# Expert layer of a two-layer trunk: gate and up columns in groups of 1024, scatter and gather at other places, down rows and h in another order

## The chip, the cores and the metric

One core of one Trainium2 chip runs the whole program. The metric is the device time of one execution in microseconds. The profile shows one such execution, with the engines TensorE (PE, with its weight loads as PEld), VectorE (DVE), ScalarE (ACT), GpSimd (POOL) and the queue that issues the weight transfers (SP).

## The reference, cut to what matters

The trunk has two layers on 256 tokens of 1024 values, everything in f32. The change lies in the last sub-layer, a mixture of eight experts, of which each token uses two:

```python
def swiglu(u, w_gate, w_up, w_down):
    return (jax.nn.silu(u @ w_gate) * (u @ w_up)) @ w_down

for e in range(N_EXPERTS):          # 8; w_gate, w_up: 1024 x 3584, w_down: 3584 x 1024
    y = y + combine[:, e:e + 1] * swiglu(t, w_gate[e], w_up[e], w_down[e])
```

`combine` holds, for each token, the softmax weights of its two best experts and zeros for the other six.

## The kernel before, in words

**Precision.** Every weight w is split into w_hi (rounded to the matmul type, by ScalarE, L524) and w_lo = w - w_hi (by VectorE, L1285), and so is every activation. A product is three matmuls into one PSUM bank: hi x w_hi, hi x w_lo, lo x w_hi (`three_passes`, L838 to L840). The activations are the stationary operand, 512 columns of weights stream.

**Weights.** They come in parts of 1 MB, 2048 words in each of the 128 partitions. SP issues one DMA for a part as soon as one of six raw slots is free, which is when VectorE has made the low half of the part six before it (L447). ScalarE then waits for the raw part and for one of four split buffers, which TensorE frees at the end of the part four before it; VectorE follows. A gate or up part holds four blocks of 128 rows by 512 columns, so runs of 2 KB; a down part two blocks of 128 whole rows, so runs of 4 KB in two places. An expert has 42 parts, 14 of each kind, of 12 matmuls each.

**One expert.** Only the tokens that chose it are worked on, up to 128. A gather (L1158, two halves of 512 values) multiplies x by a selection matrix; ScalarE adds scale and shift (L763, L769) and VectorE makes the low half (L1714). Then seven groups of 512 columns: gate into GATE_B, silu by ScalarE (L787), up into UP_B, multiplication by VectorE (L1734) gives h. h is turned by four transposes into TURN_B (L886), copied by ScalarE (hf_hi, L664) and differenced by VectorE (hf_lo, L1522), and 512 rows of down are accumulated into two banks, Y_B[0] and Y_B[1].

**The order on TensorE** (L1223 on): gate g, turn of h of group g-1, up g, down g-1. Behind groups 2 and 4 stands a gather for the next expert. Behind the last turn stands the scatter of the expert before: four pairs of matmuls (L1170, L1171) with the matrix `put` spread its output to the tokens, into two banks in turn, and VectorE adds each to y, weighted (L1706); the third pair waits for the first addition. Only then comes the last down product. Behind it ScalarE and VectorE split the output (ye_hi L801, ye_lo L1748) for the next expert's scatter.

**The order on ScalarE and VectorE** is written out as well. Splits are woven between the small operations by `ahead_in_pair(r, unit, more)`: before it goes on, the engine has split all parts up to `more` behind the end of `unit`. An engine that waits holds up all that stands behind it. Four passes of a loop do a pair of experts each; the last pass of ScalarE and VectorE is written out behind it.

Of the kernel before, what the change touches and what calls it, by code (L numbers as in the profile page):

```python
# [25 lines left out]
ALU = mybir.AluOpType  # L26
ACT = mybir.ActivationFunctionType
# [8 lines left out]
P = 128  # L36
# [4 lines left out]
W = 512  # L41
# [21 lines left out]
EGROUPS = D_FFE // W  # L63
ADA_UNITS = 6 * D // W
PARTS_PER_EXPERT = 6 * EGROUPS
# [42 lines left out]
def expert_units():  # L108

    s = [("gate", 0), ("up", 0)]  # L110
    for g in range(1, EGROUPS):
        s += [("gate", g), ("up", g), ("down", g - 1)]
    return s + [("down", EGROUPS - 1)]


EXPERT_UNITS = expert_units()

EXPERT_END = {u: 2 * i + 1 for i, u in enumerate(EXPERT_UNITS)}


def trunk_kernel(nc, x, c, positions, ada_w, ada_b, ln_g, ln_b, attn_w_in, attn_w_out, rec_w_in,
                 rec_lb_logits, rec_norm_w, rec_w_out, ffn_w_gate, ffn_w_up, ffn_w_down, router_w,
                 moe_w_gate, moe_w_up, moe_w_down, out):
    with ExitStack() as ctx:
# [62 lines left out]
        Y_B = bank[4:8]  # L187

# [17 lines left out]
        ks_t = tok[:, :, D:2 * D]  # L206
        intra = flat_d[:, 0:2 * SEQ].rearrange("p (b s) -> p b s", b=2)
# [92 lines left out]
        def raw_source(unit, h, e=None):  # L300

            kind, a = unit
            if e is not None:
                if kind == "down":
                    w = moe_w_down[0].rearrange("e (k p) n -> p e k n", p=P)
                    src = w[:, bass.ds(e, 1), 4 * a + 2 * h:4 * a + 2 * h + 2, :]
                else:
                    w = (moe_w_gate if kind == "gate" else moe_w_up)[0].rearrange("e (k p) n -> p e k n", p=P)
                    src = w[:, bass.ds(e, 1), 4 * h:4 * h + 4, a * W:(a + 1) * W]
                return src.rearrange("p e k n -> p (e k) n"), PART  # L310
            if kind == "down":
                lo = FGROUPS[a][0] + 2 * h * P
                return ffn_w_down[0, lo:lo + 2 * P, :].rearrange("(k p) n -> p k n", p=P), PART
# [54 lines left out]
        def expert_used(p, pr, i):  # L368

            r, j = divmod(i, PARTS_PER_EXPERT)  # L370
            (kind, g), h = EXPERT_UNITS[j // 2], j % 2
            if h == 0:
                return firsts_used, pr * PARTS_PER_EXPERT + (
                    FIRSTS0 + p * NE * PARTS_PER_EXPERT // 2 + i // 2 + 1)
            return moe_sems[p][EXPERT_DONE[kind]], pr * (2 * EGROUPS) + (r * EGROUPS + g + 1)
# [8 lines left out]
        class Splits:  # L384
# [24 lines left out]
            def ahead_in_pair(self, r, unit, more=3):  # L409


                stop = r * PARTS_PER_EXPERT + EXPERT_END[unit] + more
# [10 lines left out]
        def _(sp):  # L423
# [15 lines left out]
            def expert_weights(p):  # L439
                with sp.Fori(0, NE) as e:  # L440
                    for j in range(PARTS_PER_EXPERT):
# [3 lines left out]
                        src, n = raw_source(EXPERT_UNITS[j // 2], j % 2, e)  # L445
# [62 lines left out]
        def _(act):  # L508
# [246 lines left out]
            def experts(p):  # L755
# [22 lines left out]
                def pair_of_experts(pr, final):  # L778
                    splits.start_pair(p, pr, final)
                    for r in range(2):  # L780
                        for g in range(EGROUPS):

                            step = r * EGROUPS + g
                            done = pr * (2 * EGROUPS) + step
                            splits.ahead_in_pair(r, ("gate", g))
                            act.wait_ge(me["gate_full"], done + 1)
                            act.activation(h_t[:, step % 2, :], GATE_B[:], ACT.Silu).then_inc(me["silu_ready"], 1)  # L787
                            if g >= 1:
                                turned_hi(done, W, me["hturn_full"], me["hf_hi_ready"])
                            if g in (2, 4):  # L790

                                half = g // 2 - 1
                                splits.ahead_in_pair(r, ("down", g - 1))
                                gathered(pr * 4 + (2 * r + 2 + half + 1), half, (r + 1) % 2)
                        splits.ahead_in_pair(r, ("down", EGROUPS - 2))
                        turned_hi(pr * (2 * EGROUPS) + (r + 1) * EGROUPS, W, me["hturn_full"], me["hf_hi_ready"])
                        splits.ahead_in_pair(r, ("down", EGROUPS - 1))
# [988 lines left out]
```

## Time and profile before

| | |
|---|---|
| time, median of 3 runs | 1674.21 us (1672.21 to 1674.58) |
| the profiled execution | 1666.73 us, span 1664.9 us, mean TensorE clock 0.962 |
| busy | PE 1514.9 us (91%), DVE 1327.5 (80%), ACT 1007.1 (60%), POOL 3.6 |
| expert stage | from about 633 us (first gate product) to 1644 us (last addition) |
| DMA | 482.67 MB, mean 290 GB/s over the span |

Busy time of TensorE counts the whole way of a matmul through the array; matmuls overlap, so the pace is read from one start to the next. A row of the timeline gives start, time, engine, line, operation, what it writes and reads, and how many instructions were merged; in brackets stands the idle time of the engine before it and what ended it.

### The profile page before, as it was taken

Reading aid. Unit: us, or ns where it says so; the run is one execution under the profiler, and the core shown is the slowest. Engines: PE = TensorE matmul, PEld = TensorE weight load, DVE = VectorE, ACT = ScalarE, POOL = GpSimd, SP = SyncE. Lnnn points to the kernel's source line nnn. Section 1 sums busy time; section 2 is a strip of 40 time slices with the busy share of each in tenths; the row PEclk is TensorE's granted clock in tenths of the full one; section 3 lists DMA queues with packets and bytes.
Section 4 is the critical chain, followed back from the end, with each engine's and each line's share of the span. In section 5 each row is a group of like instructions: output and inputs, shape, how many; then the busy total and the mean of one; then the engine's idle time right before and its main releaser. Section 6 shows DMA issues by size and latency. Waiting matters only on the chain.

```text
span 1664.9 us, 19316 instructions
## 1 busy us (share of the span) xinstructions
PE 1514.9 (91%) x7077; PEld 1249.1 (75%) x7077; DVE 1327.5 (80%) x1215; ACT 1007.1 (60%) x917; POOL 3.6 (0%) x33
## 2 busy tenths in 40 slices
PE   2896799997798779999999999999999999999993
PEld 2684678886676667887887887887887887887882
DVE  6876778776866576888888888888888888888885
ACT  1545433333547337776777777777776776776771
POOL 0000000000000000000000000000000000000000
PEclk9999899998898878999999999999999999999997
DMA  9892588876655135999999999999999999999970
GB/s 352 298 319 72 173 296 303 301 239 225 211 193 177 52 101 206 360 362 336 360 363 332 361 362 339 361 359 333 367 356 336 363 358 334 353 362 335 370 290 27
DMA packets 211964, 482.67 MB, mean 290 GB/s; under 512 B 8812, under 2 KB 10892, under 8 KB 211876
## 3 DMA queue, kind: packets, MB, share of 16 engines
q1 hardware_dynamic: 209124, 476.15, 78.9%
q10 hardware_dynamic: 2752, 5.28, 1.0%
q8 instruction: 64, 1.05, 0.2%
q14 instruction: 24, 0.20, 0.0%
HBM read 480.35 MB, written 1.05 MB: 289 GB/s over the span
## 4 chain that ended last, share of the span: by engine, by line
PE 79%; DVE 12%; ACT 5%; issue 2%; DMA 1%; SPq 0%; DVEq 0%; ACTq 0%
PE bank L838 24%; PE bank L840 23%; PE bank L839 23%; DVE w_lo L1285 3%; DVE y_t L1305 3%; PE bank L886 2%; PE bank L1158 2%; ACT w_hi L532 1%; ACT big_a L557 1%; ACT w_hi L524 1%; DMA raw<-in_ada_w 1%; PE bank L1170 1%; DVE x_t L1398 0%; PE bank L1137 0%; DVE y_t L1706 0%
## 5 line engine op out<-in xcount | busy, mean ns | idle before, releaser
L1285 DVE TENSOR_TENSOR w_lo<-raw,w_hi 128x2048 fp32r<-128x2048 f32 (+1 forms) x407 | 917.1, 2277 | 115.5 <-ACT w_hi L524 85.6
L524 ACT ACTIVATE w_hi<-raw 128x2048 fp32r<-128x2048 f32 x336 | 641.8, 1918 | 181.8 <-PE bank L840 180.2
L838 PE MATMUL bank<-w_hi,l_hi 128*128 128x512 f32 (+1 forms) x1376 | 549.4, 399 | 17.5 <-DVE w_lo L1285 9.4
L840 PE MATMUL bank<-w_hi,l_lo 128*128 128x512 f32 (+1 forms) x1376 | 538.3, 391 | 0.0
L839 PE MATMUL bank<-w_lo,l_hi 128*128 128x512 f32 (+1 forms) x1376 | 538.1, 391 | 0.0
L838 PEld LDWEIGHTS bank<-w_hi,l_hi 128*128 128x128 f32 x1376 | 262.8, 191 | 72.3 <-issue 15.8
L840 PEld LDWEIGHTS bank<-w_hi,l_lo 128*128 128x128 f32 x1376 | 262.2, 191 | 55.0
L839 PEld LDWEIGHTS bank<-w_lo,l_hi 128*128 128x128 f32 x1376 | 263.3, 191 | 50.9 <-issue 0.2
L838 PE MATMUL bank<-w_hi,hf_hi 128*128 128x512 f32 x536 | 208.9, 390 | 0.0
L840 PE MATMUL bank<-w_hi,hf_lo 128*128 128x512 f32 x536 | 208.7, 389 | 0.0
L839 PE MATMUL bank<-w_lo,hf_hi 128*128 128x512 f32 x536 | 208.7, 389 | 0.0
L532 ACT ACTIVATE w_hi<-raw 128x2048 fp32r<-128x2048 f32 (+1 forms) x71 | 130.9, 1863 | 52.7 <-PE bank L840 48.0
L1305 DVE SCALAR_TENSOR_TENSOR y_t<-raw,ccol,y_t 128x512 f32<-128x512 f32 x168 | 126.3, 752 | 5.5
L838 PEld LDWEIGHTS bank<-w_hi,hf_hi 128*128 128x128 f32 x536 | 100.6, 188 | 21.2 <-DVE hf_lo L1522 0.2
L839 PEld LDWEIGHTS bank<-w_lo,hf_hi 128*128 128x128 f32 x536 | 100.6, 188 | 21.2 <-issue 0.2
L840 PEld LDWEIGHTS bank<-w_hi,hf_lo 128*128 128x128 f32 x536 | 100.6, 188 | 20.9
L664 ACT ACTIVATE hf_hi<-bank 128x512 fp32r<-128x512 f32 (+1 forms) x68 | 39.9, 587 | 77.5 <-PE bank L1011 65.0
L1522 DVE TENSOR_TENSOR hf_lo<-bank,hf_hi 128x512 fp32r<-128x512 f32 (+1 forms) x68 | 46.0, 677 | 25.8 <-ACT hf_hi L664 25.8
L582 ACT ACTIVATE tok<-bank 128x512 f32<-128x512 f32 x36 | 21.1, 596 | 67.2 <-PE bank L840 61.5
L763 ACT ACTIVATE big_a<-bank,modc 128x128 f32<-128x128 f32 x72 | 27.2, 459 | 51.1 <-PE bank L1158 51.1
L886 PE MATMUL bank<-ident,tok 128*128 128x128 f32 x304 | 47.5, 284 | 10.9 <-DVE tok L1618 7.9
L886 PEld LDWEIGHTS bank<-ident,tok 128*128 128x128 f32 x304 | 38.8, 145 | 20.7 <-DVE tok L1618 8.5
(216 smaller groups left out, 789.9 us busy)
## 6 DMA issues: line engine op xcount, KB each, us to landing
raw<-in_moe_w_gate SPq DMA_DIRECT2D x112, 1024.0 KB, 7.3
raw<-in_moe_w_up SPq DMA_DIRECT2D x112, 1024.0 KB, 7.3
raw<-in_moe_w_down SPq DMA_DIRECT2D x112, 1024.0 KB, 6.7
raw<-in_ada_w SPq DMA_DIRECT2D x48, 1024.0 KB, 6.2
raw<-in_rec_w_in SPq DMA_DIRECT2D x16, 1024.0 KB, 6.2
raw<-in_attn_w_in SPq DMA_DIRECT2D x12, 1024.0 KB, 6.2
raw<-in_ffn_w_down SPq DMA_DIRECT2D x11, 1024.0 KB, 4.9
raw<-in_ffn_w_gate SPq DMA_DIRECT2D x10, 1024.0 KB, 5.3
```

The lines of the kernel that those rows point to most:

```text
L524: act.activation(w_hi[:, m % SPLITS, :], raw[:, raw_i % SLOTS, :], ACT.Copy).then_inc(hi_ready, 1)
L532: act.activation(w_hi[:, m % SPLITS, 0:n], raw[:, i % SLOTS, 0:n], ACT.Copy).then_inc(hi_ready, 1)
L664: act.activation(hf_hi[:, 0:width // P, :].rearrange("p k s -> p (k s)"), TURN_B[:, 0:width], ACT.Copy).then_inc(ready, 1)
L763: ins = act.activation(temp_flat[:, k * P:(k + 1) * P], SMALL_B[:, j * P:(j + 1) * P], ACT.Identity, scale=modc[:, 1, 4 * KD + k:4 * KD + ...
L838: pe.matmul(dst, hi, w_hi_k, start=start, stop=False)
L839: pe.matmul(dst, hi, w_lo_k, start=False, stop=False)
L840: return pe.matmul(dst, lo, w_hi_k, start=False, stop=stop)
L886: ins = pe.transpose(dst[:, j * P:(j + 1) * P], ins_of(j), ident[:])
L1158: ins = pe.matmul(SMALL_B[:, j * P:(j + 1) * P], x_t[:, t, k * P:(k + 1) * P], pick[:, bass.ds(e * SEQ + t * P, P)], start=(t == 0), stop= ...
L1285: dve.tensor_tensor(w_lo[:, m % SPLITS, 0:n], raw[:, raw_i % SLOTS, 0:n], w_hi[:, m % SPLITS, 0:n].bitcast(F32), ALU.subtract).then_inc(ra ...
L1305: ins = dve.scalar_tensor_tensor(out=dst, in0=w[:, k, :], scalar=ccol[:, kk:kk + 1], in1=dst, op0=ALU.mult, op1=ALU.add)
L1522: dve.tensor_tensor(hf_lo[:, 0:width // P, :].rearrange("p k s -> p (k s)"), TURN_B[:, 0:width], hf_hi[:, 0:width // P, :].rearrange("p k ...
```

## The change

- Gate and up come in groups of 1024 columns, three of them, and a last one of 512. A part is now two blocks of 128 rows by 1024 columns (4 KB runs); in the last group four by 512 as before. Gate writes banks 0 and 6, up banks 1 and 7. h of a group lies in `wide_h`, two buffers of 1024.
- A down part is 256 neighbouring rows, two of them to each partition (8 KB in one run). Row 2p + k of a block lies in partition p, so h is turned with a stride of two: transpose k takes every second column.
- The order on TensorE is: gate 0, scatter pair 0, up 0, scatter pair 1; for each later group gate, turn, first half of up, (group 1: scatter pair 2; group 2: first gather), down, turn, second half of up, (group 1: scatter pair 3), down; then the last turn, the second gather, the last down. The scatter uses one bank, SMALL_B, and each pair waits for the addition of the pair before.
- At the very end four banks that are free take the last scatter without a wait, and its `put` is copied earlier (`next_put`, in group 2 of each expert).
- Splits run ahead to two parts behind the part named (`taken + 2`).

```diff
+WIDE = 1024
+EGROUPS = -(-D_FFE // WIDE)
+EHALVES = D_FFE // W
...
+def expert_parts():
+
+    s = []
+    for g in range(EGROUPS):
+        n = 2 * halves_of(g)
+        s += [("gate", g, j) for j in range(n)]
+        if g == 0:
+            s += [("up", g, j) for j in range(n)]
+        else:
+            for half in range(2):
+                s += [("up", g, j) for j in range(half * n // 2, (half + 1) * n // 2)]
+                s += [("down", 2 * (g - 1) + half, j) for j in range(2)]
+    return s + [("down", EHALVES - 1, j) for j in range(2)]
...
+        WIDE_GATE_B, WIDE_UP_B = (bank[0], bank[6]), (bank[1], bank[7])
...
-                    w = moe_w_down[0].rearrange("e (k p) n -> p e k n", p=P)
-                    src = w[:, bass.ds(e, 1), 4 * a + 2 * h:4 * a + 2 * h + 2, :]
+                    w = moe_w_down[0].rearrange("e (a p k) n -> p e a (k n)", p=P, k=2)
+                    src = w[:, bass.ds(e, 1), 2 * g + j:2 * g + j + 1, :]
...
+                    n, k = halves_of(g) * W, KD // (2 * halves_of(g))
+                    src = w[:, bass.ds(e, 1), j * k:(j + 1) * k, g * WIDE:g * WIDE + n]
...
+            def ahead_in_pair(self, r, taken, more=2):
+                stop = r * PARTS_PER_EXPERT + taken + more
...
+                        splits.ahead_in_pair(r, EXPERT_AT["down", EHALVES - 1, 0])
+                        turned(EHALVES - 1)
+                        gathered(pr * 4 + (2 * r + 4), 1, (r + 1) % 2)
+                        splits.ahead_in_pair(r, PARTS_PER_EXPERT)
...
+                            pe.wait_ge(me["h_ready"], n if s == EHALVES - 1 or s % 2 else n + 1)
+                            h = wide_h[s // 2 % 2][:, s % 2, :]
+                            rows = h.rearrange("s (a p k) -> s a k p", a=2, k=2)
+                            turn_four(TURN_B, lambda j: rows[:, j // 2, j % 2, :]).then_inc(me["hturn_full"], 1)
...
+                        def scatter_last(n):
+
+                            event = pr * 2 + r
+                            if n == 0:
+                                pe.wait_ge(me["put_ready"], event + 1)
+                            else:
+                                pe.wait_ge(me["put_added"], event * 4 + n)
+                            scatter(SMALL_B, n)
+
+                        gate(0)
+                        scatter_last(0)
+                        up(0, range(4))
+                        scatter_last(1)
+                        for g in range(1, EGROUPS):
+                            n = halves_of(g)
+                            gate(g)
+                            turn_h(2 * g - 2)
+                            up(g, range(n))
+                            if g == 1:
+                                scatter_last(2)
+                            if g == 2:
+
+                                pe.wait_ge(me["put_added"], (pr * 2 + r) * 4 + 4)
+                                gather(pr * 2 + (r + 1), 0)
+                            down(2 * g - 2)
+                            turn_h(2 * g - 1)
+                            up(g, range(n, 2 * n))
+                            if g == 1:
+                                scatter_last(3)
+                            down(2 * g - 1)
+                        turn_h(EHALVES - 1)
+
+                        pe.wait_ge(me["ue_ready"], pr * 4 + (2 * r + 3))
+                        gather(pr * 2 + (r + 1), 1)
+                        down(EHALVES - 1)
...
+                        splits.ahead_in_pair(r, EXPERT_AT["up", 0, 0])
+                        add_output(event, 0, SMALL_B)
+                        splits.ahead_in_pair(r, EXPERT_AT["gate", 1, 0])
+                        make_wide_h(0)
+                        add_output(event, 1, SMALL_B)
+                        for g in range(1, EGROUPS):
+                            splits.ahead_in_pair(r, EXPERT_AT["up", g, 0])
+                            turned(2 * g - 2)
+                            if g == 1:
+                                splits.ahead_in_pair(r, EXPERT_AT["down", 0, 0])
+                                add_output(event, 2, SMALL_B)
+                            if g == 2:
+
+                                splits.ahead_in_pair(r, EXPERT_AT["down", 2 * g - 2, 0])
+                                gathered_low(pr * 4 + (2 * r + 3), 0, (r + 1) % 2)
+                            splits.ahead_in_pair(r, EXPERT_AT["down", 2 * g - 2, 1] + 1)
+                            turned(2 * g - 1)
+                            splits.ahead_in_pair(r, EXPERT_AT["down", 2 * g - 1, 0])
+                            make_wide_h(g)
+                            if g == 1:
+                                add_output(event, 3, SMALL_B)
+
+                                dve.wait_ge(me["put_added"], event * 4 + 4)
+                            if g == 2:
+                                next_put(event + 1)
+                        splits.ahead_in_pair(r, EXPERT_AT["down", EHALVES - 1, 0])
+                        turned(EHALVES - 1)
+                        gathered_low(pr * 4 + (2 * r + 4), 1, (r + 1) % 2)
```

The last two blocks of lines are TensorE's and VectorE's order; ScalarE's follows VectorE's, with the silus and the copies in place of the multiplications and differences.

## Rows read from the trace of the kernel before

**Rows 1.** The page's chain that ended last, shares by engine.

```profile
PE 79%; DVE 12%; ACT 5%; issue 2%; DMA 1%; SPq 0%; DVEq 0%; ACTq 0%
```

**Rows 2.** Busy times by stretch, one expert; columns in its own words, GB/s last.

```profile
core 0: us, PE busy (x) PEld busy (x) DVE busy (x) ACT busy (x) POOL busy (x), PEclk, DMA share, GB/s
...
1001.37:1126.41 125.04, 123.54 (x573) 102.26 (x572) 108.17 (x67) 91.90 (x68) 0.00 (x0) 1.00 0.96 354
```

**Rows 3.** Waits, 750 to 1640 us: waiting engine, releaser, total, times, longest.

```profile
ACT w_hi L524 <- PE bank L840: 151.1, 181, 4.3
```

**Rows 4.** Timeline, TensorE, one scatter: start, time, engine, line, operation.

```profile
1126.77 0.48 PE L1170 MATMUL bank<-ye_hi,put 128*128 128x512 f32 x1
...
1127.32 0.40 PE L1170 MATMUL bank<-ye_hi,put 128*128 128x512 f32 x1
...
1127.55 0.39 PE L1171 MATMUL bank<-ye_lo,put 128*128 128x512 f32 x1
...
1129.44 0.50 PE L1170 MATMUL bank<-ye_hi,put 128*128 128x512 f32 x1 [1.50 <-DVE y_t L1706]
1129.78 0.39 PE L1171 MATMUL bank<-ye_lo,put 128*128 128x512 f32 x1
...
1130.67 0.39 PE L838 MATMUL bank<-w_hi,hf_hi 128*128 128x512 f32 x1
```

**Rows 5.** Timeline, TensorE, first product of an expert and its first two turns.

```profile
1011.11 0.39 PE L838 MATMUL bank<-w_hi,l_hi 128*128 128x512 f32 x1
...
1027.43 0.60 PE L886 MATMUL bank<-ident,tok 128*128 128x128 f32 x4
...
1044.24 0.60 PE L886 MATMUL bank<-ident,tok 128*128 128x128 f32 x4
```

**Rows 6.** Timeline, TensorE and VectorE, a gather and what follows it.

```profile
1180.83 1.95 PE L1158 MATMUL bank<-arena,x_t 128*128 x16
1182.53 0.48 PE L838 MATMUL bank<-w_hi,l_hi 128*128 128x512 f32 x1
1182.85 0.40 PE L839 MATMUL bank<-w_lo,l_hi 128*128 128x512 f32 x1
...
1186.83 4.50 DVE L1285 TENSOR_TENSOR w_lo<-raw,w_hi 128x2048 fp32r<-128x2048 f32 x2 [1.11 <-ACT w_hi L524]
1191.24 0.68 DVE L1522 TENSOR_TENSOR hf_lo<-bank,hf_hi 128x512 fp32r<-128x512 f32 x1
1191.84 2.28 DVE L1285 TENSOR_TENSOR w_lo<-raw,w_hi 128x2048 fp32r<-128x2048 f32 x1
```

**Rows 7.** Timeline, VectorE and TensorE, the last scatter.

```profile
1639.32 0.16 DVE L1698 COPY comb_now<-comb_all 128x2 f32<-128x2 f32 x1
1639.38 0.28 DVE L1699 CAST put<-arena 128x256 fp32r<-128x256 f32 x1
1639.82 0.47 PE L1170 MATMUL bank<-ye_hi,put 128*128 128x512 f32 x1 [2.44 <-DVE put L1699]
...
1640.56 1.41 DVE L1706 SCALAR_TENSOR_TENSOR y_t<-bank,comb_now,y_t 128x512 f32<-128x512 f32 x2 [0.89 <-PE bank L1171]
1642.62 1.60 DVE L1706 SCALAR_TENSOR_TENSOR y_t<-bank,comb_now,y_t 128x512 f32<-128x512 f32 x2 [0.66 <-PE bank L1171]
```

**Rows 8.** Timeline, a turn, its loads, and ScalarE's start behind the part before.

```profile
1169.23 0.59 PEld L886 LDWEIGHTS bank<-ident,tok 128*128 128x128 f32 x4
1169.46 0.60 PE L886 MATMUL bank<-ident,tok 128*128 128x128 f32 x4
...
1169.66 0.60 ACT L787 ACTIVATE tok<-bank 128x512 f32<-128x512 f32 x1 [0.80 <-PE bank L840]
```

**Rows 9.** Instructions by shape, 650 to 1665 us: busy and mean ns, idle before.

```profile
L1285 DVE TENSOR_TENSOR w_lo<-raw,w_hi 128x2048 fp32r<-128x2048 f32 x329 | 744.6, 2288 | 71.6 <-ACT w_hi L524 70.1
L524 ACT ACTIVATE w_hi<-raw 128x2048 fp32r<-128x2048 f32 x328 | 626.6, 1918 | 168.3 <-PE bank L840 166.7
```

**Rows 10.** The page's DMA issues: KB each and median us to landing.

```profile
raw<-in_moe_w_gate SPq DMA_DIRECT2D x112, 1024.0 KB, 7.3
...
raw<-in_moe_w_down SPq DMA_DIRECT2D x112, 1024.0 KB, 6.7
```

More of the change, by code:

```diff
@@ L105, with halves_of, ends_unit @@
 assert PARTS_PER_EXPERT % SLOTS == 0 and PARTS_PER_PAIR % SPLITS == 0
[L108 to L118, printed above, removed]
+def halves_of(g):
+    return 2 if (g + 1) * WIDE <= D_FFE else 1
+def expert_parts():
[10 more added lines that the diff above has]
+    return s + [("down", EHALVES - 1, j) for j in range(2)]
+EXPERT_PARTS = expert_parts()
+EXPERT_AT = {u: i for i, u in enumerate(EXPERT_PARTS)}
+assert len(EXPERT_PARTS) == PARTS_PER_EXPERT
+def ends_unit(part):
+    kind, g, j = part
+    return j == (1 if kind == "down" else 2 * halves_of(g) - 1)
+EXPERT_FIRSTS = [sum(not ends_unit(u) for u in EXPERT_PARTS[:i + 1]) for i in range(PARTS_PER_EXPERT)]
 def trunk_kernel(nc, x, c, positions, ada_w, ada_b, ln_g, ln_b, attn_w_in, attn_w_out, rec_w_in,
@@ L780, in pair_of_experts @@
                     for r in range(2):
[L781 to L794, printed above, removed]
@@ L795, in pair_of_experts, with silus @@
[L795 to L799 removed]
+                        def silus(g):
+                            act.wait_ge(me["gate_full"], pr * (2 * EGROUPS) + (r * EGROUPS + g + 1))
+                            for half in range(halves_of(g)):
+                                act.activation(wide_h[g % 2][:, half, :], WIDE_GATE_B[half][:],
+                                               ACT.Silu).then_inc(me["silu_ready"], 1)
@@ L1238, in experts, with used_part, product_parts @@
-                        turn_h(pr * (2 * EGROUPS) + (r + 1) * EGROUPS, (r + 1) * EGROUPS - 1)
-                        scatter(pr * 2 + r)
-                        down(EGROUPS - 1)
+                        def used_part(ins, part):
+                            if not ends_unit(part):
+                                ins.then_inc(firsts_used, 1)
+                        def product_parts(banks, kind, g, js):
+                            n, k_n = halves_of(g), KD // (2 * halves_of(g))
+                            for j in js:
+                                whi, wlo = chunks(part_of((kind, g, j)), k_n, n * W)
+                                if kind == "gate" and g == 0 and j % 2 == 0:
+                                    pe.wait_ge(me["ue_split"], pr * 4 + (2 * r + j // 2 + 1))
+                                for half in range(n):
+                                    hs = slice(half * W, (half + 1) * W)
+                                    for k in range(k_n):
+                                        kk = k_n * j + k
+                                        ins = three_passes(banks[half][:], ue_hi[:, r, kk, :], ue_lo[:, r, kk, :],
+                                                           whi[:, k, hs], wlo[:, k, hs],
+                                                           start=(kk == 0), stop=(kk == KD - 1))
+                                used_part(ins, (kind, g, j))
+                            return ins
```

166 lines of the change are left out of this document (76 added, 90 removed).

## The prediction

> **What bounds the kernel now.** I read the chain that ended last first: the reader is to see that TensorE holds 79% of it [rows 1]. Then the table by stretches, cut from one expert's scatter to the next: of 125.04 us TensorE is busy 123.54, its clock is granted in full, VectorE is busy 108.17, and the DMA engines have a share of 0.96 [rows 2]. Eight such stretches, some 1000 us, are the expert stage, and only there does the change act. Then the list of waits inside the stage: ScalarE waits 151.1 us for TensorE to give a buffer back, nothing there waits for a transfer, and TensorE's own wait is the scatter's, for VectorE's additions [rows 3, 4]. So what counts is TensorE's queue.
>
> Its terms, from the timeline. From 1011.11 to the turn at 1027.43 run 72 products of 512 columns: 16.32 us, 0.2267 us each. A part (12 products) takes 2.72 us, 42 parts of an expert 114.2 us. From that turn to the next at 1044.24 it is 16.81 us with 72 products again, so a turn (four transposes of 128 columns) costs 0.49 us, the slower start behind it included [rows 5]. A gather takes 1.70 us (1180.83 to 1182.53) and the product after it 0.09 more than usual: 1.8 us; a gather's ScalarE work delays the next VectorE split to 6.0 us after the gather's start, 1186.83 against 1180.83 [rows 6]. The scatter lasts from 1126.77 to 1130.67, 3.90 us, of which 1.50 us are idle: its third product needs the bank that VectorE reads first. Behind that stop the products come 0.34 us apart, not 0.23 [rows 4]. The sum 114.2 + 7 x 0.49 + 2 x 1.8 + 3.9 = 125.1 gives back the 125.04. There is nothing else to remove but the scatter's stall.
>
> **The change part by part.**
>
> *Scatter spread.* Four pairs of products stand behind gate 0, up 0, the first half of up 1 and its second half; between two lie at least 5.44 us of products, and an addition takes 0.70 us (1.41 for two [rows 7]). Each of the four waits on PE is long met, so a pair costs 2 x 0.23 = 0.46 us (1127.32 to 1127.55 [rows 4]), four 1.84 us. Gain: 3.90 - 1.84 = 2.06 us an expert. VectorE's additions stay four; they move behind splits that have room (below).
>
> *What the scatter covered.* It stood between the turn of the last 512 columns of h and their down product, and hid the way turn, ScalarE copy, VectorE difference. The second gather takes its place: cover 0.49 + 1.8 = 2.29 us instead of the scatter's 3.90 behind the turn. Count from that turn's start. VectorE has the two last splits of down ahead of the difference. Part 42 (the next gate's first; parts count from 0) needs the buffer of part 38, which ends 2.72 us before the turn; ScalarE starts 0.20 us after a part's end (1169.66 against 1169.46 [rows 8]) and takes 1.92 us, VectorE 2.29 us [rows 9]: the split ends at about -2.52 + 1.92 + 0.04 + 2.29 = 1.73. The difference follows, 0.68 us less an overlap of 0.09: 2.32, and 0.1 for the signal. That is 0.13 us after the cover has ended. A stop also costs the loads' head start, between 0 and 3 x 0.11 us by the spacing above. I take 0.3 us an expert for both, the low end being 0 (VectorE free earlier) and the high one 1.0 (one small VectorE instruction of 0.68 us in front).
>
> *Wide groups.* The products are as many as before. Gate, silu, multiplication and turn now come in groups of 1024, the last group 512. The wide groups have at least 5.44 us between a turn and its down product, as now. The narrow one is the tight spot: an expert's h has seven slices of 512 columns, 0 to 6, and between the turn of slice 4 and its down product stands one part only. Count from the start of the gather in the third group. TensorE: gather 1.8, two down parts 5.44, turn 0.49, four parts 10.88, gate 5.44, turn 0.49, one up part 2.72: it wants slice 4 at 27.26. VectorE: next split at 6.0 [rows 6]; then without a pause eight splits at 2.205 us (two took 1186.83 to 1191.24), the difference of slice 3 and two multiplications at 0.60 each (1191.24 to 1191.84 [rows 6]), the copies for the next scatter 0.34 (1639.32 to 1639.66 [rows 7]), and slice 4's difference, 0.68: 6.0 + 17.64 + 1.80 + 0.34 + 0.68 = 26.46. With 0.1 for the signal it is in time by 0.7 us. Slice 5: the split ahead of it ends 1.73 us after the turn, the difference at 2.32, wanted at 0.49 + 2.72 = 3.21; 0.8 us to spare. I take no stall for either; bounds 0 and 0.5 us each. The first parts of the next expert: the split of its fourth part follows the late gather and the split of the expert's output; by the same count it is ready some 1.5 us early.
>
> *h turned with a stride of two.* The 28 transposes of an expert read every other word. No row shows TensorE reading so. Now a turn costs 0.49 us, and its four weight loads stand with 0.59 us in the record [rows 5, 8], partly beside other work. Bounds: nothing, or a doubling, 0.49 us a turn, or 0.59 if the doubled loads stand bare: 0 to 4.1 us an expert (less than nothing is out, since no fewer words are read). I take nothing: the nearest row is the same turn, unstrided. The Trainium skill, Advanced Engine Details and Errata, SBUF Cachelines, says that reads keep full rate as long as a 16-byte line is hit at least twice; a stride of two 4-byte words hits it just twice, so by it this rival falls. No run here shows it yet.
>
> *Weights.* 336 transfers of 1 MB stay; gate and up rows are read in runs of 4 KB instead of 2, down in runs of 8 KB instead of 4. From issue to landing the 2 KB runs take 7.3 us, the 4 KB runs 6.7 [rows 10]. So I expect some 0.6 us less, bounds 0.6 less and 0.6 more; neither reaches TensorE, as a raw slot is empty for some 10 us before its next part is split (six parts are 16.3 us, splitting takes 1.92 + 2.29) and nothing in the stage waits for a transfer now [rows 3]. Cost and gain 0; uncovered, it would be the 0.6 us once per part in which the cover failed. The DMA work, 0.96 x 125.04 = 120.0 us an expert [rows 2], must fit into 123.3 us. It does without any gain from longer runs.
>
> *The end.* The copies for the last scatter (0.34 us) come earlier, and four banks replace two: from the first product at 1639.82 to the end of the last addition at 1644.22 it takes 4.40 us now [rows 7], then 0.74 + 4 x 0.70 = 3.54. Gain 0.34 + 0.86 = 1.2 us. The start is set by the gathers and turns ahead of the stage and doesn't move.
>
> **Sum.** 8 x (2.06 - 0.3) + 1.2 = 15.3 us. The profiled execution took 1666.73 us (span 1664.9) and would take 1651.4; the median shown is 1674.21, 7.5 us above it, and I apply the difference there: 1659 us. Own range: all stalls away, 8 x 2.06 + 1.2 = 17.7, 1656.5, and 2 us below that for the scatter of the runs; at the other end 1666, with half of the gain lost.
>
> **Rivals.**
>
> (a) The cover fails at three places. If VectorE or ScalarE runs 0.7 us later than in my sums, slices 4, 5 and 6 each stop TensorE. At 1 us late slice 4 costs 0.3, slice 6 1.1, each with up to 0.3 for the restart: 2.0 us an expert, the whole gain. Time 1667 to 1674. For it: VectorE is busy 86% of the stretch and runs 20 us there without a pause. Against: the durations hardly vary, and each stop gives VectorE time back.
>
> (b) Slower: the strided turn. It sits in the turns alone, 56 of them in the stage. If a turn takes over 0.27 us more (15.3 / 56), the kernel is slower than before; doubled, at 0.49 us, it loses 27 us, 1686; at 0.59 us 33 us, 1692. For it: no row shows such a read. Against: only the turn's loads are exposed, the products keep theirs hidden.
>
> (c) The transfers become the bound, or the change doesn't do what it says. At a share of 0.96, 354 GB/s, [rows 2] a full share is 120.0 us an expert, against the 123.3 us wanted; if queueing keeps them from going past 0.96, nothing is gained, 1673 to 1674. For it: the share is high. Against: no wait for a transfer, and shorter landing with longer runs.
>
> **How the numbers follow.** Forecast (1655 to 1666) 0.67; (a) 0.14, about half of it so near to 1674 that it is not told from no change; (b) 0.12; (c) 0.05; below 1655 0.02. What can't be told from no change is 0.2%, 3.3 us, so within 1670.9 to 1677.5. Faster 0.67 + 0.02 + 0.07 = 0.76; same 0.07 + 0.05 = 0.12; slower 0.12. The range that holds 8 in 10 leaves out (b) and part of (a) and (c): 1654 to 1673.
>
> **What would show it.** An expert's stretch of 123.0 to 123.6 us in the profile after; scatter products 0.23 us apart with no idle time of TensorE ahead of them; one short stop of TensorE, 0.1 to 0.5 us, at the last down of an expert, released by VectorE's hf_lo, and none at slices 4 and 5; turns still at 0.49 us; landings of 6 to 7 us and a DMA share under 0.96; the last addition 3.5 us after the first closing scatter product. I am wrong if waits of TensorE for hf_lo sum to over 1 us an expert, if a turn costs over 0.6 us, or if splits wait for raw weights.

## The result, and the profile after

| | before | after |
|---|---|---|
| time, median of 20 runs each | 1673.72 us (1667.49 to 1675.42) | 1668.26 us (1662.37 to 1671.23) |
| the profiled execution | 1666.73 us, span 1664.9 us | 1667.71 us, span 1665.7 us |
| expert stage: first gate product to end of last addition | 633.33 to 1644.22, 1010.89 us | 638.44 to 1644.94, 1006.50 us |

The ratio of the two times is 0.9968, with a 95% interval of 0.9961 to 0.9976: the change makes the kernel 5.5 us faster, 0.3%. The forecast was a gain of 15.3 us. The two profiled executions alone would show nothing, because the stage starts 5.11 us later in the one after; the code ahead of it is the same, and in the fourteen profiles of this study it starts anywhere from 630.75 to 640.57 us. So the stages are compared from their own first product, and times over many runs.

The chain that ended last, by engine, after the change; TensorE holds a little more of it [rows 1]:

```profile
PE 80%; DVE 11%; ACT 5%; issue 2%; DMA 1%; SPq 0%; DVEq 0%; ACTq 0%
```

Two experts of the kernel after, each from first gate product to the next expert's, and then 2.6 us of a third; columns as in [rows 2]:

```profile
890.00:1013.86 123.86, 123.83 (x572) 103.19 (x573) 106.25 (x66) 92.42 (x68) 0.00 (x0) 1.00 0.97 356
1265.75:1391.86 126.11, 123.86 (x574) 102.92 (x572) 110.48 (x68) 94.27 (x72) 0.00 (x0) 1.00 0.95 351
...
1141.20:1143.80 2.60, 2.60 (x8) 2.03 (x7) 2.60 (x2) 0.78 (x1) 0.00 (x0) 0.50 1.02 406
```

The first is close to the forecast of 123.0 to 123.6: 123.86 us, hardly an idle moment of TensorE. The second is over a microsecond longer than an expert of before [rows 2], and TensorE is idle for 2.25 us of it. The third line, 2.6 us at a granted clock of 0.50 (the 1.2 GHz level), comes right behind another such stop. Expert 123.86 ends in the middle of a pair; expert 126.11 ends at the jump of the loop over pairs. The timeline of TensorE at a jump, after:

```profile
1137.37 0.39 PE L877 MATMUL bank<-w_hi,hf_lo 128*128 128x512 f32 x1
1140.28 0.49 PE L875 MATMUL bank<-w_hi,l_hi 128*128 128x512 f32 x1 [2.52 <-issue]
1140.61 0.39 PE L876 MATMUL bank<-w_lo,l_hi 128*128 128x512 f32 x1
1140.84 0.53 PE L877 MATMUL bank<-w_hi,l_lo 128*128 128x512 f32 x1
1141.16 0.63 PE L875 MATMUL bank<-w_hi,l_hi 128*128 128x512 f32 x1
1141.59 0.63 PE L876 MATMUL bank<-w_lo,l_hi 128*128 128x512 f32 x1
```

Between the last down product of one pair and the first gate product of the next lie 2.91 us instead of 0.23, and no semaphore ends the gap: the brackets say "issue", time in which the engine waits for nothing that the profile shows. The list of waits over the stage (waiting engine, what it waits for, total, times, longest) has it twice, for the matmul and for its weight load:

```profile
PEld bank L875 <- issue: 9.4, 10, 2.9
PE bank L875 <- issue: 6.6, 3, 2.5
```

The same lines of before, in the same view, were short:

```profile
PEld bank L838 <- issue: 2.2, 3, 1.2
PE bank L838 <- issue: 1.0, 2, 0.7
```

The prediction read that list and named the scatter's wait as TensorE's own. Those two lines are the step that it left out.

The stage put together from TensorE's starts, each matmul counted up to the next one's start (one execution each, us):

| | before | after | difference | predicted |
|---|---|---|---|---|
| 64 scatter products | 30.93 | 15.04 | -15.9 | -16.5 |
| 16 half gathers and the wait behind them | 27.21 | 29.25 | +2.0 | +2.4 |
| 224 transposes (56 turns) | 19.82 | 22.25 | +2.4 | 0 |
| last down to first gate at three jumps | 2.09 | 7.77 | +5.7 | 0 |
| all other products, 8 and 15 of them about 0.427 us apart, at the lower clock | 923.6 | 926.3 | +2.7 | 0 |
| last down product to end of last addition | 7.23 | 5.91 | -1.3 | -1.2 |
| sum | 1010.89 | 1006.50 | -4.4 | -15.3 |

Of the +2.7, seven more products at the lower of the two clocks are 7 x 0.20 = 1.4 us; most of the rest is a pitch of 0.2276 instead of 0.2273 us over some 3900 products. The sum of -4.4 in one execution stands against -5.5 over twenty. It falls 10.9 us short of the forecast: the jumps hold 5.7 of them, the lower clock behind one of them 1.4, the transposes 2.4.

### The profile page after: what moved, and what is told of

Same layout as the page of the kernel before. It is cut to its first block, busy times and chain, and to the rows that moved or that the text cites. A ratio compares the mean times of both kernels' runs of the same rounds, so it can differ in the third digit from the quotient of the medians.

```text
span 1665.7 us, 19348 instructions
## 1 busy us (share of the span) xinstructions
PE 1521.2 (91%) x7077; PEld 1260.5 (76%) x7077; DVE 1327.4 (80%) x1215; ACT 1007.3 (60%) x917; POOL 3.6 (0%) x33
## 4 chain that ended last, share of the span: by engine, by line
PE 80%; DVE 11%; ACT 5%; issue 2%; DMA 1%; SPq 0%; DVEq 0%; ACTq 0%
PE bank L875 24%; PE bank L877 24%; PE bank L876 23%; DVE y_t L1381 3%; DVE w_lo L1361 3%; PE bank L923 2%; PE bank L1195 2%; ACT w_hi L560 1%; ACT big_a L585 1%; DMA raw<-in_ada_w 1%; PE bank L1201 0%; PE bank L1202 0%; DVE x_t L1474 0%; ACT big_a L791 0%; PE bank L1174 0%
## 5 line engine op out<-in xcount | busy, mean ns | idle before, releaser
L923 PEld LDWEIGHTS bank<-ident,tok 128*128 128x128 f32 x304 | 46.3, 192 | 18.5 <-DVE tok L1694 8.5
L585 ACT ACTIVATE big_a<-bank,modc 128x128 f32<-128x128 f32 x64 | 23.8, 458 | 50.1 <-DVE modc L1391 30.3
```

What stands on the lines that cost most here:

```text
L585: ins = act.activation(big_a[:, k, t * P:(t + 1) * P], b[:, j * P:(j + 1) * P], **affine(k))
L923: ins = pe.transpose(dst[:, j * P:(j + 1) * P], ins_of(j), ident[:])
```

## Experiments

Twelve kernels, each timed beside the kernel before on the same chip; three chips were used, so the ratios compare better than the times. T1 is the theory that the jump costs what TensorE's instruction sequence loses by standing at the wait for h just ahead of it. T2, below, replaced it. In the expectations of e1 to e3 and of e6 the theories are numbered anew, and each text says what it means by them.

| run | time, us | ratio to before | interval |
|---|---|---|---|
| e1, after, loop written out | 1657.33 | 0.9903 | 0.9888 to 0.9919 |
| e2, before, loop written out | 1668.57 | 0.9966 | 0.9954 to 0.9978 |
| e3, after, old down rows and turns | 1664.68 | 0.9943 | 0.9926 to 0.9961 |
| e6, before, scatter in four banks | 1662.45 | 0.9936 | 0.9918 to 0.9955 |
| e10, after, wait for h at the matmul | 1667.93 | 0.9973 | 0.9961 to 0.9986 |
| e5, after, hf_lo before the split | 1657.62 | 0.9911 | 0.9892 to 0.9931 |
| e11, after, one load held | 1658.89 | 0.9912 | 0.9898 to 0.9926 |
| e12, e6 with one load held | 1654.17 | 0.9896 | 0.9880 to 0.9912 |
| e13, e5 with old rows | 1656.17 | 0.9903 | 0.9887 to 0.9918 |
| e9, e5 with loop written out | 1654.55 | 0.9892 | 0.9876 to 0.9907 |
| e7, e6 with loop written out | 1654.15 | 0.9887 | 0.9868 to 0.9906 |
| e8, e13 with loop written out | 1653.33 | 0.9878 | 0.9857 to 0.9899 |

### Is it the jump? Loop written out, in the kernel after (e1) and before (e2)

```diff
-                with pe.Fori(0, NE // 2) as pr:
+                for pr in range(NE // 2):
```

> The changed kernel with TensorE's loop over pairs of experts written out four times; the other engines keep their loops. In its profile TensorE stops 1.86, 2.52 and 2.22 us ahead of the first product of a pass, put down to issue, and runs at the lower clock behind one of them. Theory 1 (the jump back): these stops are the time until the instructions at the loop's head are there again, and without a jump they are gone: 7.1 us of stops and 1.5 us of slow clock less, 1668.3 - 8.6 = 1660. Theory 2 (the stops come with the pair's boundary itself: ScalarE's and VectorE's loops and table loads there, or raw weights late): they stay, 1668, under another releaser.

> The kernel before with TensorE's loop written out. Its three stops there sum to 1.4 us. Theory 1: 1.4 us less, 1672.3, which can hardly be told from 1673.7. Theory 2: no change. If it gains 5 us or more, the loop cost the kernel before something that its profile puts elsewhere, and my account of the changed kernel's loss is wrong by as much.

e1: 1657.33 us, 10.9 less than the kernel after. TensorE at the place of the first jump, in e1:

```profile
886.51 0.39 PE L877 MATMUL bank<-w_hi,hf_lo 128*128 128x512 f32 x1
886.74 0.39 PE L875 MATMUL bank<-w_hi,l_hi 128*128 128x512 f32 x1
```

0.23 us, the ordinary distance: the stops belong to the jump. e2 gained 4.9 us by its medians (1673.43 for the kernel before beside it) where its trace shows the stage 1.4 us shorter, which is what the stops were worth. The other 3.5 us are not explained by the jumps' stops. Of e1's 10.9 us its trace shows 9.0 in the stage (997.5 us), so some 2 us may be of the same kind.

### The rows, or the order? Old rows in the kernel after (e3), four banks in the kernel before (e6)

```diff
-                    w = moe_w_down[0].rearrange("e (a p k) n -> p e a (k n)", p=P, k=2)
-                    src = w[:, bass.ds(e, 1), 2 * g + j:2 * g + j + 1, :]
+                    w = moe_w_down[0].rearrange("e (k p) n -> p e k n", p=P)
+                    src = w[:, bass.ds(e, 1), 4 * g + 2 * j:4 * g + 2 * j + 2, :]
...
-                            turn_four(TURN_B, lambda j: rows[:, j // 2, j % 2, :]).then_inc(me["hturn_full"], 1)
+                            turn_four(TURN_B, lambda j: h[:, j * P:(j + 1) * P]).then_inc(me["hturn_full"], 1)
```

> The changed kernel with the down rows and the turn of h as before (4 KB in two places, no stride); all else as changed. The turns' weight loads took 139 ns before and 204 ns in the changed kernel. Theory 1: loads at 139 ns again, 0.386 us between a turn's first transpose and the next product down to 0.354, some 2 us less in all, 1666; the three stops stay at 1.9 to 2.5 us. Theory 3 (the longer runs of 8 KB delay the reading of instructions, which goes through the same DMA engines): the three stops shrink to about 1 us as well, 1662.

```diff
-                        if n >= 2:
-                            pe.wait_ge(me["put_added"], event * 4 + (n - 1))
-                        pe.matmul(Y_B[2 + n % 2][:], put[:, t * P:(t + 1) * P], ye_hi[:, hs], start=True, stop=False)
+                        b = (Y_B[2], Y_B[3], GATE_B, UP_B)[n]
+                        pe.matmul(b[:], put[:, t * P:(t + 1) * P], ye_hi[:, hs], start=True, stop=False)
...
+                        pe.wait_ge(me["put_added"], pr * 8 + 4 * r)
```

The additions read the same four banks, and gate 0 of the next expert waits for them (last line).

> The kernel before with one edit: its scatter uses four banks (the gate and up banks beside its two), so no product waits for an addition; groups of 512, order, rows and loop are as before. Gain of the scatter 8 x 2.0 = 16 us. Theory 1 (between the end of the last wait for hf_lo, at which TensorE's sequencer stands, and the first product behind the jump lie a fixed 7.5 to 8 us, and only the work queued behind that wait hides them): the work behind the wait falls by the same 2 us, so the three stops grow from 0.05 to 0.9 us to some 2 us: 1673.7 - 16 + 7 = 1665. Theory 3 (long packets) or a cost of the wide order: this kernel has neither, the stops stay under 0.9 us, 1658.

Timeline of TensorE at the second jump, first e3, then e6:

```profile
1135.21 0.39 PE L877 MATMUL bank<-w_hi,hf_lo 128*128 128x512 f32 x1
1137.62 0.49 PE L875 MATMUL bank<-w_hi,l_hi 128*128 128x512 f32 x1 [2.03 <-issue]
```

```profile
1134.52 0.39 PE L840 MATMUL bank<-w_hi,hf_lo 128*128 128x512 f32 x1
1137.53 0.49 PE L838 MATMUL bank<-w_hi,l_hi 128*128 128x512 f32 x1 [2.62 <-issue]
```

The stops stay with the old rows (2.32, 2.41, 2.51 us from start to start), so the 8 KB runs do not make them; and they appear in the kernel before (1.81, 3.01, 2.67) as soon as its scatter no longer stalls. So the stalled scatter had hidden the jump. e3 also shows what the stride costs: by shape, the turns' weight loads of the kernel after and then of e3 (count, busy us, mean ns, idle before):

```profile
L923 PEld LDWEIGHTS bank<-ident,tok 128*128 128x128 f32 x224 | 35.4, 202 | 4.5
```

```profile
L923 PEld LDWEIGHTS bank<-ident,tok 128*128 128x128 f32 x224 | 27.8, 139 | 7.2
```

202 ns with the stride of two, 139 without (139 in the kernel before, too). e3 takes back the stride and the 8 KB rows together; that the stride makes the loads long is the likelier reading, as the loads read h and not the rows, but it was not tried alone. The 224 transposes take 22.25 us of the stage after and 20.44 in e3.

### Where the sequence waits (e10), and when h is there (e5)

By T1 the wait for h stands on a register instruction ahead of the matmul and holds the whole sequence. e10 asks for the weights first, and was meant to make the wait for h the matmul's own:

```diff
-                            pe.wait_ge(me["hf_ready"], pr * (2 * EHALVES) + (r * EHALVES + s + 1))
-                            if s == 0:
-                                pe.wait_ge(me["ye_split"], pr * 4 + (2 * r + 1))
                             for j in range(2):
                                 m = part_of(("down", s, j))
+                                if j == 0:
+                                    if s == 0:
+                                        pe.wait_ge(me["ye_split"], pr * 4 + (2 * r + 1))
+                                    pe.wait_ge(me["hf_ready"], pr * (2 * EHALVES) + (r * EHALVES + s + 1))
```

> The changed kernel with one edit: in the down products TensorE asks for the buffer of the raw weights (raw_used, together with the split of y at slice 4) before it asks for h (hf_ready), so that the instruction which waits for h is the matmul itself and no register instruction ahead of it. Theory 1 (the stops of 2.25, 2.91 and 2.61 us at the three jumps come from the instruction sequence being held at the register instruction that waits for h, so that the jump and the reading of the instructions behind it begin too late): the sequence can run ahead by the length of one wait for h and the products behind it, the stops shrink to 0.9 us or less each, some 5 us in all, and the half-clock products behind one of them go as well: 1661 us (1659 to 1664). Rival (only the order of work on TensorE's array decides when the jump can be read; where a wait stands does not matter): the stops stay at 1.8 to 3.0 us and the time is 1668 us (1666 to 1670).

```diff
-                        splits.ahead_in_pair(r, EXPERT_AT["down", EHALVES - 1, 0])
+                        splits.ahead_in_pair(r, EXPERT_AT["down", EHALVES - 1, 0], 1)
                         turned(EHALVES - 1)
+                        splits.ahead_in_pair(r, EXPERT_AT["down", EHALVES - 1, 0])
                         gathered_low(pr * 4 + (2 * r + 4), 1, (r + 1) % 2)
```

> The changed kernel with one edit: VectorE makes the low part of h for the last slice (hf_lo of slice 6) ahead of the split that stands before it now, so that TensorE's last down products do not wait for it. Theory (that wait is the 0.28 us by which the second gather's place has grown in each of the eight experts, and it also delays the wait behind which the jump is read): 8 x 0.28 = 2.2 us go in the experts and 0.3 us at each of three jumps, so 1665 us (1664 to 1667). Rival (the split that now comes later delays the next expert's first gate by as much): 1668 us, with 0.3 us of new waits for the split at the first gate of each expert.

e10: 1667.93, no gain; its stops are 2.07, 2.20 and 2.88 us. But the edit did not do what it was meant to. In its trace the wait for h at the last down still stands on an instruction of the sequencer, 0.08 us ahead of the weight load, and the branch comes 1.73 us behind the end of hf_lo, as in the kernel after. So e10 says nothing about T1. e5: 1657.62, three times the gain that T1 gave it. VectorE and TensorE in e5, at the gather and at the jump:

```profile
881.78 0.69 DVE L1598 TENSOR_TENSOR hf_lo<-bank,hf_hi 128x512 fp32r<-128x512 f32 x1 [1.78 <-ACT hf_hi L692]
882.39 2.28 DVE L1361 TENSOR_TENSOR w_lo<-raw,w_hi 128x2048 fp32r<-128x2048 f32 x1
...
880.96 1.95 PE L1195 MATMUL bank<-arena,x_t 128*128 x16
882.66 0.47 PE L875 MATMUL bank<-w_hi,hf_hi 128*128 128x512 f32 x1
...
888.00 0.39 PE L877 MATMUL bank<-w_hi,hf_lo 128*128 128x512 f32 x1
888.29 0.49 PE L875 MATMUL bank<-w_hi,l_hi 128*128 128x512 f32 x1
```

The last down starts 1.70 us after the gather (1.98 in the kernel after), so the wait for hf_lo is gone: 16 half gathers take 27.22 us instead of 29.25. But the stop at the jump is gone too, 0.29 us from start to start, although h is there 5.8 us ahead of the first gate product, hardly other than in the kernel after (882.28 to 887.98, where that product should have come). T1 can't give that: the branch still comes 1.77 us behind the end of hf_lo (1.73 in the kernel after), and the stop is gone. What else did the edit move? The split behind hf_lo ends at 884.67 and not at 881.68, and the end of that split is what lets SyncE issue a weight load.

So I read the branch itself. TensorE's sequencer at the loop's line, duration in ns as least, median and greatest of the four passes (the least is the last pass, which does not jump), in before, after, e5 and e11:

```profile
L1192 PEldq COMPARE_BRANCH  x4: 83/3934/4596, 881.5 to 1633.2; - x4
```

```profile
L1218 PEldq COMPARE_BRANCH  x4: 82/5899/6387, 884.0 to 1635.3; - x4
```

```profile
L1218 PEldq COMPARE_BRANCH  x4: 82/3592/3782, 884.2 to 1625.2; - x4
```

```profile
L1224 PEldq COMPARE_BRANCH  x4: 83/3659/3947, 886.2 to 1628.9; - x4
```

A branch that is not taken lasts 0.08 us, one that jumps back 3.5 to 6.4 us. It is met some 3.7 us before the last down product starts, as the sequencer runs ahead of the array. While it lasts, a transfer of 16 KB on the queue of instructions is seen. The Trainium skill, Runtime: NRT & Kernel Launch, Instruction fetch mechanics, says that a taken branch whose target lies outside the pages that are held forces a fetch by DMA before the engine goes on; the trace agrees, and in its records that fetch is the 16 KB. The transfer takes 0.9 to 1.3 us, and where TensorE stops for it the first product starts 1.6 to 1.9 us behind its end, in all kernels. What differs is when it begins. Worked out from the records of the branch, of SyncE's issues and of the packets, at the three jumps (us):

| | last load issued ahead of the branch by | branch to start of the read | stop beyond the usual 0.23 |
|---|---|---|---|
| before | 4.0 | 1.2 to 2.1 | 0.1 to 0.9 |
| after | 2.3 | 3.2 to 3.9 | 2.0 to 2.7 |
| e3 | 2.3 | 3.4 to 3.6 | 2.1 to 2.3 |
| e6 | 2.3 | 2.7 to 3.8 | 1.6 to 2.8 |
| e10 | 2.3 | 3.1 to 3.9 | 1.8 to 2.7 |
| e5 | 4.2 | 1.0 to 1.3 | 0 to 0.1 |

In the stretch from the branch of the kernel after at 884.01 to the read, and then the stretch of the read (packets and bytes; queue 8 carries instructions):

```profile
DMA packets 337, 1.31 MB, mean 419 GB/s; under 512 B 16, under 2 KB 16, under 8 KB 337
...
q1 hardware_dynamic: 337, 1.31, 103.4%
```

```profile
DMA packets 65, 0.22 MB, mean 189 GB/s; under 512 B 15, under 2 KB 15, under 8 KB 64
...
q8 instruction: 1, 0.02, 5.6%
```

For 3.14 us the engines move 1.31 MB of weights at full share, and only when these run low, at 887.2, does the read begin; 0.20 MB of weights still move beside it. That is T2: the read stands behind the weight transfers issued ahead of the branch. Counted from the issue of the last of these loads, it begins 5.0 to 6.4 us later in all nine kernels that keep the loop. Every trace also has a branch without weights: behind the stage TensorE jumps over the code for an overflow (`pe.If`, L1325 in the kernel after), when the last load was issued 28 to 33 us earlier. There the read begins 1.0 to 1.5 us after the branch, and the branch lasts 3.3 to 4.0 us. How the DMA engines order the two kinds of transfer is not shown. The scatter's stall had set the branch 1.7 us later against VectorE's splits (3.45 us from the end of hf_lo to the branch before, 1.73 after), and so against the loads that these release.

### One load held, nothing else: in the kernel after (e11) and in e6 (e12)

```diff
                        sp.wait_ge(raw_used, e * PARTS_PER_EXPERT + (i - SLOTS + 1))
+                        if late and j == 6:
+                            sp.wait_ge(moe_sems[p]["ue_hi_ready"], 2 * e + 2)
```

`late` is set for all experts but the first; e12 waits there for `put_added`, the four additions of the expert before.

> The changed kernel with one edit, on SyncE alone: the load of each expert's seventh weight part (1 MB), which is issued 2.3 us before TensorE's branch at each jump, waits for the second gathered half, that is until 0.6 us after that branch. Theory 2 (TensorE's branch is taken early enough, 3.7 us before its last product starts, but the read of 16 KB of instructions that it asks for does not begin before the weight transfers issued ahead of it have drained; with the spread scatter one load more stands ahead of it): the time from branch to read falls from 3.2 to 3.9 us to about 1.2 us, the stops from 2.3 to 2.9 us to 0.5 us or less, the half-clock products behind them go; 7.1 + 1.4 = 8.5 us: 1660 us (1658 to 1662), and the 0.28 us wait for the low part of h stays in every expert. Theory 1 (the stop comes from the late wait for h, which holds TensorE's sequencer; moving hf_lo cured it for that reason): stops and time stay, 1668 us.

> The kernel before with the scatter's products in four banks (as in the run of that edit alone, 1662.5 us) and the same hold on SyncE: the seventh part of each expert is loaded only when the four additions of the expert before are done, 0.9 us after the branch instead of 2.3 us before it. Theory 2: the stops of 1.8 to 3.0 us shrink to 0.5 us or less, 6.5 us in all: 1656 us (1654 to 1658), with groups of 512 and the old rows. Theory 1: 1662.5 us, nothing changes.

e11: 1658.89, 9.4 less than the kernel after; e12: 1654.17, 8.3 less than e6 by the medians and 6.7 by the ratios, each beside its own runs of the kernel before. In both the last load ahead of the branch now stands 4.5 to 4.8 us ahead of it, the read begins 0.95 to 1.6 us after it, and the stops beyond the usual are 0 to 0.5 us. e11 from its branch at 886.17 to the read, then the stretch of the read:

```profile
DMA packets 89, 0.34 MB, mean 366 GB/s; under 512 B 6, under 2 KB 6, under 8 KB 89
...
q1 hardware_dynamic: 89, 0.34, 89.1%
```

```profile
DMA packets 53, 0.19 MB, mean 145 GB/s; under 512 B 10, under 2 KB 10, under 8 KB 52
...
q8 instruction: 1, 0.02, 5.9%
```

0.34 MB instead of 1.31 stand before the read. No program but SyncE's was touched, the wait for hf_lo stays (29.24 us for the gathers), and the branch still comes 1.73 us behind the end of hf_lo, so T1 is out. The stage is 8.55 us shorter in the trace (997.95). That shows T2, with one correction to the expectation's wording: it is not one load more that stands ahead of the branch, but the same load 1.7 us nearer to it.

### What adds up (e13, e9, e8, e7)

e13 is e5 with e3's rows; e9 is e5 with the loop written out; e8 has all three; e7 is e6 with the loop written out.

> The changed kernel with the loop kept, hf_lo of the last slice ahead of the split (1657.6 us alone) and the rows and turns of the kernel before (stride one). If the turns with a stride of two cost 2 us in all, as the turns' pitch in the trace says (0.1007 against 0.0885 us, 224 turns), and nothing else hangs on the rows: 1655.8 us (1654.5 to 1657.5). If the rows are free and the 3.6 us that they gave together with the stops were the stops': 1657.6 us.

> The changed kernel with hf_lo first and the loop over pairs written out. Theory 2 (with hf_lo first the jumps cost 0.3 us or less, so there is nothing left for the written-out loop to give): 1657.3 us (1656 to 1658.5). Rival (a jump costs something besides the stop that the trace shows, as the 4.9 us which the written-out loop gave the kernel before, against 1.4 us of stops in its trace, would have it): 1655 us or less.

> The changed kernel with three edits together: the loop over four pairs of experts written out (no jump), down weights and turns in the rows of the kernel before (stride one), and hf_lo of the last slice ahead of the split. If the three costs found so far (jumps with their half-clock products about 9 to 11 us, strided turns 2 us in the trace, hf_lo 2.2 us) are separate and add up: 1668.3 - 11 - 2 - 2.2 = 1653 us (1651 to 1656). If they overlap (the rows and the low part of h only moved the stops at the jump, which are gone here): no better than the loop alone written out, 1657 us.

> The kernel before with two edits: the scatter's four products go to four banks (no wait between them), and the loop over pairs of experts is written out (no jump). Theory 1 (the scatter's stall of 2 us an expert, 16 us in all, is worth its whole length only where no jump has to be hidden): 1673.4 - 16 - 2 for the jumps of the kernel before = 1655.5 us (1653 to 1658). Rival (the spread scatter gives no more than it gave with the loop kept, where the time was 1662.5, less the 5 us that the written-out loop gave the kernel before, of which some lies ahead of the experts): 1657.5 to 1662 us.

e13, 1656.17: 1.5 us less than e5 by the medians, with intervals that overlap. The trace shows what the times alone would not: the transposes take 20.4 us instead of 22.3, so the turn's cost is one of its own. e8, 1653.33, and e7, 1654.15, came out as the sums said. e9 came out at 1654.55, nearer to its rival: the written-out loop gives some 3 us where no stop was left, as it does from e13 to e8 (2.8 by the medians, on two chips). In the traces the stages of e13 and e8 differ by 0.5 us (993.66 and 993.18). So something of about 3 us goes with the loop that these profiles do not place; its cause stays open. It does not touch T2, as e11 keeps the loop.

The fastest kernels are e8, e7, e12 and e9, within 1.3 us of each other and with intervals that overlap. e7 and e12 have the old groups, rows and splits: with the jump out of the way, four banks for the scatter alone give no less than all parts of the change together (e1 1657.33, e11 1658.89).

## Why the prediction was wrong, point by point

**Scatter spread: right.** 2.06 us an expert forecast, (30.93 - 15.04) / 8 = 1.99 measured. A pair of the kernel after stands between products without idle time (compare [rows 4]):

```profile
1181.37 0.39 PE L877 MATMUL bank<-w_hi,l_lo 128*128 128x512 f32 x1
1181.60 0.40 PE L1201 MATMUL bank<-ye_hi,put 128*128 128x512 f32 x1
1181.83 0.40 PE L1202 MATMUL bank<-ye_lo,put 128*128 128x512 f32 x1
1182.07 0.39 PE L875 MATMUL bank<-w_hi,hf_hi 128*128 128x512 f32 x1
```

**What the scatter covered: one half right, one half missed, and this is the step that failed.** The prediction asked what stood behind the turn, and found hf_lo: 0.3 us an expert, 0.26 measured, (29.25 - 27.21) / 8; it is 0.27 to 0.33 in seven experts and nothing in the last. In the kernel after:

```profile
881.59 0.69 DVE L1598 TENSOR_TENSOR hf_lo<-bank,hf_hi 128x512 fp32r<-128x512 f32 x1
...
880.43 1.95 PE L1195 MATMUL bank<-arena,x_t 128*128 x16
882.41 0.49 PE L875 MATMUL bank<-w_hi,hf_hi 128*128 128x512 f32 x1
```

It did not ask what stood behind the last down product, the loop's branch, and so gave the jump no term at all. The sum of the stretch closed, 125.1 against 125.04, and from that it was concluded that nothing else was there to remove. But the stretch chosen lay inside a pair up to its last scatter and did not hold a jump, where the stops were already 0.1 to 0.9 us beyond the usual. With the stall gone they rose by 5.7 us in all, and the lower clock behind one of them took 1.4 more. e11 took both away, and with them what a jump had cost before: 9.4 us by the medians, on two chips, against (7.77 - 3 x 0.23) + 1.4 = 8.5 by the table of the stage.

**Wide groups: right.** TensorE does not wait for h at slices 4 and 5: their first down products come 0.23 us behind the product before, in all eight experts.

**Strided turn: the term was mis-sized.** Taken 0 with bounds of 0 to 4.1 us an expert; measured 2.4 / 8 = 0.3 by the stage's table, 0.2 by e3. It is inside the bounds, and nothing like rival (b)'s 27 us, as the longer loads lie mostly beside other work: 224 x 63 ns are 14 us of load time, of which some 2 show. The rule cited from the Trainium skill, Advanced Engine Details and Errata, SBUF Cachelines, did not hold for these loads: 202 ns with two hits to a line, 139 with four. The measurement decides.

**Weights: the price missed, its lack of effect right.** Issue to landing after, page (KB each, median us):

```profile
raw<-in_moe_w_gate SPq DMA_DIRECT2D x112, 1024.0 KB, 7.1
...
raw<-in_moe_w_down SPq DMA_DIRECT2D x112, 1024.0 KB, 7.1
```

Runs twice as long landed 0.2 us sooner for gate and 0.4 later for down [rows 10]; 0.6 sooner was expected. No engine waited for a raw part. The queue mattered in a way the step did not look at: not by how long a load takes but by when it is issued.

**The end: right.** 1.2 us forecast, 1.3 measured; VectorE's four additions now follow each other (compare [rows 7]), and 1641.42 to 1644.94 is 3.52 us against 3.54 forecast:

```profile
1641.42 0.50 PE L1201 MATMUL bank<-ye_hi,put 128*128 128x512 f32 x1 [2.01 <-DVE ye_lo L1842]
...
1642.20 2.74 DVE L1781 SCALAR_TENSOR_TENSOR y_t<-bank,comb_now,y_t 128x512 f32<-128x512 f32 x4 [0.83 <-PE bank L1202]
```

**The rivals.** None was it. (a) named the right kind of trouble, cover that fails, and the time fell in its band, but by other waits than those at slices 4, 5 and 6. (c) put the transfers' harm into bandwidth; at a share of 0.97 an expert still took 123.86 us. None of the three signs that the prediction named for being wrong appeared either: all of them lay inside an expert, and the larger part of the loss lay between two pairs.

## What to carry to other kernels

A stall that goes takes its cover with it for everything behind it, up to and across the end of the loop; so choose the stretch for a sum such that it holds a jump, and read waits marked "issue" there. TensorE's jump back over a long body needed a transfer of its own here, and a 1 MB load issued 2.3 us ahead of the branch delayed it where one issued 4.2 us ahead did not: hold that one load back, or write the loop out. When two profiles start a stage 5 us apart, compare the stage and not the span.

## What the runs showed of the hardware

- A branch that takes TensorE back to the loop's head lasts 3.5 to 6.4 us, one not taken 0.08. Before the read begins pass 0.95 us at the least and up to 3.9 behind weight transfers; then come 0.9 to 1.3 us of reading and, where TensorE stops, 1.6 to 1.9 to the first product. The branch is met some 3.7 us ahead of the last down product, so that a jump of 4.0 us from branch to first product shows no stop (e5, e11, e13).
- Weight loads of TensorE from every other 4-byte word took 202 ns (after), those from neighbouring words 139 (before, e3).
- Behind a stop of 2.9 us at a jump of the kernel after the granted clock was 0.50 in a stretch of 2.6 us, the products 0.43 us apart. In e10 the like (0.51 over 3.0 us) came behind a stop of 2.2 us and not behind one of 2.9; in e6 a stop of 3.0 us had no such thing behind it. What decides that was not tried.
